# First attention of an encoder block on Trainium2: cumulated sums and value products one loop step later, with more softplus buffers

## The chip, the cores and the metric

The kernel runs as one program on the 8 cores of one Trainium2 chip. The metric is device time in microseconds of the slowest core. Each core takes half of the query rows of one of the four batch entries: a pair of cores shares one entry, and each computes keys and values for all 2048 positions and queries for its own 8 blocks of 128 rows.

## The reference

One residual block of a streaming encoder: two attentions side by side, an output projection, then a convolutional feed-forward part. The part that the change touches is the first of the attentions, the stick-breaking one (8 heads of 128, strictly causal, no softmax):

```
z = q @ k.T * D**-0.5
log_1m = where(mask, -softplus(z), 0)
after = reverse_cumsum(log_1m) - log_1m
a = where(mask, exp(log_sigmoid(z) + after), 0)
o = a @ v
```

The other attention is a latent one with softmax; its outputs and those of the first are normalized, joined and multiplied by `w_o`. The feed-forward part is `gelu(conv(h @ w_up_gate)) * conv(h @ w_up_val) @ w_down`.

## The kernel before

The program has stages that follow one another: A, norms, latents and the first head's q, k, v; B, the stick-breaking attention; C, the latent attention; then the output projection, the up-projection with convolution, and the down-projection. Only B is touched.

**Tiling in B.** The queries of a core are 4 slots of 260 columns (two blocks of 130: 128 rows and a halo of 2). Slot s needs 4, 8, 12 or 16 key blocks of 128. Two chains run side by side, one per PSUM bank: chain a is slot 3 (16 key blocks, last block first) and then slot 0 (4 blocks), chain b is slot 2 (12) and then slot 1 (8). One loop step t takes one key block of each chain, so a head has 20 steps and the loop 160 (t = 20 x head + head step). Blocks on the diagonal can be only 130 columns wide (`c_lo`) and get a mask added by a matmul with the identity (L841). A chain ends in head step 11 (slot 2), 15 (slot 3) and 19 (slots 0 and 1).

**The operations of a block t**, with the engine that does them:

- z(t), L838 and L841, TensorE: scores into banks 0 and 1
- EZ(t), L902, ScalarE: exp of the scores; 3 buffers
- SP(t), L924, ScalarE: ln(1 + EZ), the softplus, bf16; 2 buffers
- cumulate(t), L860, TensorE: adds the softplus, triangular matrix, into banks 2 and 3, which hold the running sum of each chain
- EC(t), L917, ScalarE: exp of that sum; 1 buffer
- complete(t), L851, TensorE: adds the rest of the block, so that the bank holds the whole sum of the block for the next one
- Am(t), L955, VectorE: EZ x EC, the weights; 2 buffers
- weigh(t), L871, TensorE: weights times values into banks 4 and 5. The first block of a chain overwrites the bank, and so waits until the chain before has been copied out.
- at a chain's end: output copy `ob` (L944, VectorE), scaled copy `oT_sb` (L947, VectorE), square `sqh` (L911, ScalarE)

**The order is written out by hand.** Each engine runs its queue in program order. In loop step t before the change:

- TensorE: z(t), projection matmuls of half step a, complete(t-2), cumulate(t-1), weigh(t-2), projection matmuls of half step b
- ScalarE: EZ(t), squares of a chain that ended in t-3, EC(t-1), SP(t)
- VectorE: evacuation of units that ended in half step a, output copies of a chain that ended in t-3, Am(t-1), evacuation of units that ended in half step b

**Projection units.** Between the attention matmuls stand those of the next head: K (4 units of 16 matmuls with 512 columns), Q (4 of 16 with 260), V (4 of 32 with 256, heads 0 to 5 only), and SS, the sum of squares of the head before. `unit_sched` spreads them by cost over the half steps; they alternate between banks 6 and 7. A unit is evacuated by VectorE (K: L807, Q: L810, V: L813). In head 7 the units are the first projections of the latent attention, in half steps 5a to 19a: SS, 16 value units, then 12 for q and k, one per half step. Worked out from `unit_sched`, these are the half steps in which a unit ends:

| heads | K | Q | V |
|---|---|---|---|
| 1 to 5 | 1b, 3b, 5a, 7b | 8b, 9b, 10a, 11a | 13a, 15a, 17a, 18b |
| 0 | 1b, 3b, 5b, 7a | 8a, 9a, 10a, 11a | 13a, 15a, 17a, 18b |
| 6 | 3a, 6a, 9a, 12b | 14a, 15b, 17a, 18b | none |

Step 19 of heads 0 to 6 has no projection matmuls. In half step 15a of heads 1 to 5 the unit's last 4 matmuls are followed by 5 of the next one. The first score matmul of a head waits for the evacuation of the last unit (`s_pje`). Stage C starts when both last output copies are done (`s_oc`).

The mask table `msk` has 5 rows of 264 columns, of which `MSB_COLS` names the columns in use: 0 to 2, 0 to 130, 0 to 132, and twice 130 to 260. It is loaded once by SyncE in stage A.

Of the kernel before, what the change touches and what calls it, by code (L numbers as in the profile page):

```python
# [7 lines left out]
F32 = mybir.dt.float32  # L8
BF16 = mybir.dt.bfloat16
# [9 lines left out]
CH = 260  # L19
# [12 lines left out]
SC_ML = 192 ** -0.5  # L32
NMS = 5
NMM = 5
# [63 lines left out]
def build_program():  # L98
# [537 lines left out]
    EZ = [AR.alloc(f"EZ{i}", [128, 2, CH], F32) for i in range(3)]  # L636
    SPt = [AR.alloc(f"SP{i}", [128, 2, CH], BF16) for i in range(2)]
    EC = AR.alloc("EC", [128, 2, CH], F32)
# [14 lines left out]
    qr = [AR.alloc("qr0", [128, 4, CHP], BF16)]  # L653
    AR.release("kT1", "vv1", "qT1", "msk", "sqh", "EZ0", "EZ1", "EZ2", "SP0", "SP1", "EC", "Am0", "Am1", "ob")
    oT_ml = AR.alloc("oT_ml", [128, 8, 4, CH], BF16)
# [172 lines left out]
    def b_pe():  # L828
        def z(t):
            h = t // 20  # L830
            if t % 20 == 0 and h > 0:
                last = unit_no[(h - 1, "V", 7 if h % 2 == 0 else 3)] if h < 7 else unit_no[(6, "Q", 3)]
                pe.wait_ge(s_pje, last + 1)
            if t >= 1:
                pe.wait_ge(s_ez, t)
            for c, (s, kb) in enumerate(pair_of(t)):
                mi, lo = msb_idx(s, kb), c_lo(s, kb)
                r = mm(PS(c, lo, CH), kT[h % 2][:, kb * 128:(kb + 1) * 128], qT[h % 2][:, s, lo:CH], start=True, stop=(mi is None))  # L838
                if mi is not None:
                    m0, m1 = MSB_COLS[mi]  # L840
                    r = mm(PS(c, m0, m1), cbf[:, IDB, :], msk[:, mi, m0:m1], start=False, stop=True)  # L841
            r.then_inc(s_z, 1)

        def complete(t):
            if t % 20 == 19:
                return
            pe.wait_ge(s_ec, t + 1)
            for c, (s, kb) in enumerate(pair_of(t)):
                if kb > 0:
                    lo = c_lo(s, kb)  # L850
                    r = mm(PS(2 + c, lo, CH), cbf[:, NCOM, :], SPt[t % 2][:, c, lo:CH], start=False, stop=True, skip_group_check=True)  # L851
            r.then_inc(s_cp, 1)

        def cumulate(t):
            pe.wait_ge(s_spl, t + 1)
            if t >= 1:
                pe.wait_ge(s_ec, t)
            for c, (s, kb) in enumerate(pair_of(t)):
                lo = c_lo(s, kb)
                r = mm(PS(2 + c, lo, CH), cbf[:, NTRI, :], SPt[t % 2][:, c, lo:CH], start=(kb == NKB[s] - 1), stop=True, skip_group_check=True)  # L860
            r.then_inc(s_c, 1)
# [15 lines left out]
        pe.wait_ge(s_cqn, 16)  # L877
        for t in range(NT + 2):
            if t < NT:
                z(t)  # L880
                for u, i in place.get(2 * t, []):
                    unit_mm(u, i)
            if 0 <= t - 2:
                complete(t - 2)
            if 0 <= t - 1 < NT:
                cumulate(t - 1)
            if 0 <= t - 2:
                weigh(t - 2)
            if t < NT:
# [3 lines left out]
    def b_act():  # L893
        act.wait_ge(s_cso, 4)
        act.wait_ge(s_cqn, 16)
        for t in range(NT + 3):
            if t < NT:
                lo = both_lo(t)
                act.wait_ge(s_z, t + 1)
                if t >= 3:  # L900
                    act.wait_ge(s_am, t - 2)
                act.activation(EZ[t % 3][:, :, lo:CH], psA[:, 0:2, lo:CH], AF.Exp).then_inc(s_ez, 1)  # L902
            e = t - 3
            if e >= 0:
                for c in completes(e):
# [5 lines left out]
                    act.activation(sqh[:, s, :], ob[:, c, :], AF.Square).then_inc(s_oq[c], 1)  # L911
            if 0 <= t - 1 < NT:
                act.wait_ge(s_c, t)
                if t >= 2:
                    act.wait_ge(s_am, t - 1)
                lo = both_lo(t - 1)
                act.activation(EC[:, :, lo:CH], psA[:, 2:4, lo:CH], AF.Exp).then_inc(s_ec, 1)  # L917
            if t < NT:
                act.wait_ge(s_ez, t + 1)
                if t >= 2:  # L920
                    act.wait_ge(s_cp, ncp[t - 1])
                    act.wait_ge(s_c, t - 1)
                lo = both_lo(t)
                act.activation(SPt[t % 2][:, :, lo:CH], EZ[t % 3][:, :, lo:CH], AF.Ln, bias=1.0).then_inc(s_spl, 1)  # L924

    def b_dve():
# [4 lines left out]

        for t in range(NT + 3):
            if t < NT:
                finished(2 * t)
            e = t - 3
            if e >= 0:
# [8 lines left out]
                for c in completes(e):  # L945
                    dve.wait_ge(s_oc[c], ends[e + 1][c])
                    dve.tensor_scalar(oT_sb[:, e // 20, pair_of(e)[c][0], :], ob[:, c, :], gp[:, GOSB + e // 20:GOSB + e // 20 + 1], None,  # L947
                                      ALU.mult).then_inc(s_oe[c], 1)
            i = t - 1
            if 0 <= i < NT:  # L950
# [3 lines left out]
                lo = both_lo(i)  # L954
                dve.tensor_tensor(Am[i % 2][:, :, lo:CH], EZ[i % 3][:, :, lo:CH], EC[:, :, lo:CH], ALU.mult).then_inc(s_am, 1)  # L955
            if e >= 0 and e % 20 == 19:
# [785 lines left out]
def _masks(r):  # L1742
    msb = np.zeros((128, NMS, CHP), dtype=np.float32)
    mml = np.zeros((128, NMM, CHP), dtype=np.float32)
    for s in (0, 1):
        qpos = _query_positions(r, s)
        valid = qpos >= 0
        for kb in range(NKB[s]):
            kpos = 128 * kb + np.arange(128)
            i = msb_idx(s, kb)  # L1750
            if i is not None:
                msb[:, i, 0:CH] = np.where(kpos[:, None] >= qpos[None, :], NEG, 0.0)
            i = mml_idx(s, kb)
# [82 lines left out]
```

## Time and profile before

| | us |
|---|---|
| median of 3 runs | 1866.88 |
| lowest and highest | 1865.94 and 1973.78 |
| the profiled execution | 1859.02 |
| its span on core 3, the slowest | 1858.0 |
| spans of the 8 cores | 1853.9 to 1858.0 |

The execution that was profiled took 1859.02 us; its span runs from the first to the last instruction of the slowest core. The mean granted TensorE clock of the cores is 0.989 to 0.994 of full speed. Of the span, stage B takes from 185.8 to 591.9 us: from its first score matmul to the first score matmul of stage C. In the rows, PE is TensorE, PEld its weight load, DVE VectorE, ACT ScalarE; L12 is line 12 of the kernel.

### The profile page before, as it was taken

To read this page: it belongs to the slowest core of one execution; us is meant where nothing else is said; L and a number is where in the kernel's file an instruction comes from. 1 tells how busy PE (TensorE), PEld (TensorE's weight loads), DVE (VectorE), ACT (ScalarE), POOL (GpSimd) and SP (SyncE) were. 2 spreads that over 40 slices of the span, in tenths; PEclk is the share of its full clock that TensorE was granted. 3 is DMA by queue.
4 is the path that set the end of the run, shared out by engine and by line. 5 is a ranking of instruction groups with operands and counts; after the bars stand their busy time and mean duration, and the time that the engine had idled before them with its cause. 6 is when DMAs were issued, how large, how long until landed. Compare 5 with 4: busy or idle time off the path is not lost.

```text
span 1858.0 us, 36997 instructions; the slowest of 8 cores (1853.9 to 1858.0 us)
## 1 busy us (share of the span) xinstructions
PE 1786.1 (96%) x13760; PEld 1288.1 (69%) x13760; DVE 806.9 (43%) x1136; ACT 727.9 (39%) x1241; POOL 108.7 (6%) x208
## 2 busy tenths in 40 slices
PE   6899999999988999899899999999999999999998
PEld 2558777777755888644488888888888885444443
DVE  6863344444446554366544444444444442101033
ACT  3532666666686666656522222222222221101021
POOL 0000000000000000000000000000000001000010
PEclk9999999999999999999999999999999999999999
DMA  9732212121122830154533343344334456644466
GB/s 232 207 65 35 35 24 36 23 35 25 24 34 43 130 49 9 43 159 144 136 69 69 74 87 69 69 80 81 69 70 85 75 92 127 123 80 79 80 156 196
DMA packets 41932, 154.08 MB, mean 83 GB/s; under 512 B 4736, under 2 KB 6160, under 8 KB 39312
## 3 DMA queue, kind: packets, MB, share of 16 engines
q0 software_dynamic: 29920, 105.40, 32.6%
q1 hardware_dynamic: 11840, 46.31, 7.5%
q8 instruction: 117, 1.92, 0.4%
q14 instruction: 55, 0.45, 0.1%
HBM read 231.91 MB, written 16.78 MB: 134 GB/s over the span
## 4 chain that ended last, share of the span: by engine, by line
PE 85%; DVE 5%; ACT 4%; issue 4%; DMA 1%; DVEq 0%; ACTq 0%; POOL 0%; SPq 0%; POOLq 0%
PE psB L1512 16%; PE psA L1512 16%; PE psA L1660 6%; PE psB L1660 6%; PE psB L780 5%; PE psB L785 4%; PE psB L782 2%; PE psB L1671 2%; PE psA L1671 2%; PE psB L1095 2%; PE psA L1117 2%; PE psB L1102 2%; PE psA L1118 2%; PE psA L341 2%; PE psA L838 2%
## 5 line engine op out<-in xcount | busy, mean ns | idle before, releaser
L1512 PE MATMUL psA<-h2T,wu 128*128 128x260 bf16 x2752 | 312.0, 274 | 0.0
L1512 PE MATMUL psB<-h2T,wu 128*128 128x260 bf16 x2752 | 312.0, 274 | 0.0
L1512 PEld LDWEIGHTS psA<-h2T,wu 128*128 128x128 bf16 x2752 | 268.8, 98 | 36.2
L1512 PEld LDWEIGHTS psB<-h2T,wu 128*128 128x128 bf16 x2752 | 268.8, 98 | 36.2
L955 DVE TENSOR_TENSOR Am<-EZ,EC 128x520 bf16<-128x520 f32 (+1 forms) x160 | 107.8, 674 | 197.6 <-ACT EC L917 196.8
L1523 ACT ACTIVATE A<-psB,gp_s 128x1040 f32<-128x1040 f32 x44 | 53.6, 1217 | 255.7 <-PE psB L1512 252.4
L1542 DVE SCALAR_TENSOR_TENSOR A<-psB,gp_s,A 128x1032 f32<-128x1032 f32 x44 | 56.9, 1293 | 187.2 <-ACT A L1523 187.2
L1523 ACT ACTIVATE A<-psA,gp_s 128x1040 f32<-128x1040 f32 x44 | 53.6, 1217 | 214.5 <-PE psA L1512 210.7
L917 ACT ACTIVATE EC<-psA 128x520 f32<-128x520 f32 (+1 forms) x160 | 92.9, 580 | 88.2 <-PE psA L860 87.4
L1660 PE MATMUL psA<-wdp,G 128*128 128x512 bf16 x528 | 119.2, 379 | 0.0
L1660 PE MATMUL psB<-wdp,G 128*128 128x512 bf16 x528 | 119.2, 379 | 0.0
L780 PE MATMUL psB<-xT,wk 128*128 128x512 bf16 x448 | 116.0, 378 | 1.5 <-DVE kT L807 1.5
L1542 DVE SCALAR_TENSOR_TENSOR A<-psA,gp_s,A 128x1032 f32<-128x1032 f32 x44 | 56.9, 1293 | 138.3 <-ACT A L1523 138.3
L1150 ACT ACTIVATE Pm<-psA 128x520 bf16<-128x520 f32 (+1 forms) x160 | 89.1, 557 | 62.9 <-PE psA L1118 40.8
L902 ACT ACTIVATE EZ<-psA 128x520 f32<-128x520 f32 (+1 forms) x160 | 92.9, 581 | 39.4 <-PE psA L841 19.0
L1679 ACT ACTIVATE junkF<-psA 128x512 bf16<-128x512 f32 x16 | 9.6, 597 | 239.0 <-PE psA L1660 207.8
L785 PE MATMUL psB<-wv,xT 128*128 128x256 bf16 x768 | 99.4, 272 | 0.0
L1691 DVE TENSOR_TENSOR y<-psA,gfp_b 128x512 f32<-128x512 f32 x12 | 8.3, 692 | 205.3 <-ACT junkF L1679 205.3
L924 ACT ACTIVATE SP<-EZ 128x520 bf16<-128x520 f32 (+1 forms) x160 | 97.0, 607 | 0.1
L1660 PEld LDWEIGHTS psB<-wdp,G 128*128 128x128 bf16 x528 | 51.7, 98 | 62.3
L1660 PEld LDWEIGHTS psA<-wdp,G 128*128 128x128 bf16 x528 | 51.7, 98 | 62.1
L1237 POOL DMA_DIRECT2D wu<-wup_p x88 | 46.5, 534 | 745.7 <-PE psB L1512 525.2
(249 smaller groups left out, 2720.5 us busy)
## 6 DMA issues: line engine op xcount, KB each, us to landing
wu<-wup_p POOLq DMA_DIRECT2D x88, 512.0 KB, 8.2
wdp<-wdn_p POOLq DMA_DIRECT2D x44, 512.0 KB, 5.3
xa<-x_p SPq DMA_DIRECT2D x32, 512.0 KB, 10.2
wo<-w_o POOLq DMA_DIRECT2D x4, 2048.0 KB, 18.6
xr<-x_own SPq DMA_DIRECT2D x8, 1024.0 KB, 7.1
x1s<-yv SPq DMA_DIRECT2D x8, 1024.0 KB, 4.7
out<-y SPq DMA_DIRECT2D x16, 384.0 KB, 4.1
wk<-wk_p POOLq DMA_DIRECT2D x8, 512.0 KB, 5.8
```

What stands on the lines that cost most here:

```text
L780: r = mm(PS(b, 0, 512), wk[:, i, :], xT[:, i, n * 512:(n + 1) * 512], start=(i == 0), stop=(i == 15))
L785: r = mm(PS(b, 256 * (i // 16), 256 * (i // 16) + 256), xT[:, k, t * 128:(t + 1) * 128], wv[:, k, :], start=(k == 0), stop=(k == 15))
L902: act.activation(EZ[t % 3][:, :, lo:CH], psA[:, 0:2, lo:CH], AF.Exp).then_inc(s_ez, 1)
L917: act.activation(EC[:, :, lo:CH], psA[:, 2:4, lo:CH], AF.Exp).then_inc(s_ec, 1)
L924: act.activation(SPt[t % 2][:, :, lo:CH], EZ[t % 3][:, :, lo:CH], AF.Ln, bias=1.0).then_inc(s_spl, 1)
L955: dve.tensor_tensor(Am[i % 2][:, :, lo:CH], EZ[i % 3][:, :, lo:CH], EC[:, :, lo:CH], ALU.mult).then_inc(s_am, 1)
L1150: act.activation(Pm[t % 3][:, :, lo:CH], psA[:, b:b + 2, lo:CH], AF.Exp, scale=SC_ML).then_inc(s_p, 1)
L1512: r = mm(PS(4 * hh + s, 0, CH), wu[i][hh][:, k, :], h2T[:, k, s, 0:CH], start=(k == 0), stop=(k == 15))
L1523: act.activation(A0[hh][:], PST(4 * hh)[:, :, 0:CH], AF.Identity, scale=gp[:, CW2 + col:CW2 + col + 1], bias=gp[:, CB + col:CB + col + 1]) ...
L1542: dve.scalar_tensor_tensor(A1[hh][:], U[:, :, 1:CH - 1], gp[:, CW1 + col:CW1 + col + 1], A0[hh][:, :, 2:CH], ALU.mult, ALU.add).then_inc(s ...
L1660: r = mm(PS(tb, 0, 512), G[:, c, tb * 128:(tb + 1) * 128], wdp[cc][:, q, :], start=(c == 0), stop=(c == NCT - 1))
L1671: r = mm(PS(tb, 0, 512), G[:, c, tb * 128:(tb + 1) * 128], wdp[c // 4][:, c % 4, :], start=(c == 0), stop=(c == NCT - 1))
```

## The change

In loop step t the attention work behind the softplus moves by one step: TensorE does complete(t-3), cumulate(t-2), weigh(t-3); ScalarE EC(t-2) and the squares of a chain that ended in t-4; VectorE the output copies of such a chain and Am(t-2). z, EZ, SP and the projection units stay where they are. The loops run one step further. EZ gets a fourth buffer and SP a third. To make room, the mask table keeps three rows, two of which hold two masks in different columns.

```diff
-NMS = 5
+NMS = 3
+MSB_ROW = [0, 1, 2, 0, 1]
...
-    SPt = [AR.alloc(f"SP{i}", [128, 2, CH], BF16) for i in range(2)]
+    SPt = [AR.alloc(f"SP{i}", [128, 2, CH], BF16) for i in range(3)]
+    EZ.append(AR.alloc("EZ3", [128, 2, CH], F32))
...
-                    r = mm(PS(c, m0, m1), cbf[:, IDB, :], msk[:, mi, m0:m1], start=False, stop=True)
+                    r = mm(PS(c, m0, m1), cbf[:, IDB, :], msk[:, MSB_ROW[mi], m0:m1], start=False, stop=True)
...
-        for t in range(NT + 2):
+        for t in range(NT + 3):
...
-            if 0 <= t - 2:
-                complete(t - 2)
-            if 0 <= t - 1 < NT:
-                cumulate(t - 1)
-            if 0 <= t - 2:
-                weigh(t - 2)
+            if 0 <= t - 3:
+                complete(t - 3)
+            if 0 <= t - 2 < NT:
+                cumulate(t - 2)
+            if 0 <= t - 3:
+                weigh(t - 3)
...
-                if t >= 3:
-                    act.wait_ge(s_am, t - 2)
-                act.activation(EZ[t % 3][:, :, lo:CH], psA[:, 0:2, lo:CH], AF.Exp).then_inc(s_ez, 1)
-            e = t - 3
+                if t >= 4:
+                    act.wait_ge(s_am, t - 3)
+                act.activation(EZ[t % 4][:, :, lo:CH], psA[:, 0:2, lo:CH], AF.Exp).then_inc(s_ez, 1)
+            e = t - 4
...
-            if 0 <= t - 1 < NT:
-                act.wait_ge(s_c, t)
-                if t >= 2:
-                    act.wait_ge(s_am, t - 1)
-                lo = both_lo(t - 1)
+            i = t - 2
+            if 0 <= i < NT:
+                act.wait_ge(s_c, i + 1)
+                if i >= 1:
+                    act.wait_ge(s_am, i)
+                lo = both_lo(i)
                 act.activation(EC[:, :, lo:CH], psA[:, 2:4, lo:CH], AF.Exp).then_inc(s_ec, 1)
...
-                if t >= 2:
-                    act.wait_ge(s_cp, ncp[t - 1])
-                    act.wait_ge(s_c, t - 1)
+                if t >= 3:
+                    act.wait_ge(s_cp, ncp[t - 2])
+                    act.wait_ge(s_c, t - 2)
...
     def b_dve():
...
-            e = t - 3
+            e = t - 4
...
-            i = t - 1
+            i = t - 2
...
-                dve.tensor_tensor(Am[i % 2][:, :, lo:CH], EZ[i % 3][:, :, lo:CH], EC[:, :, lo:CH], ALU.mult).then_inc(s_am, 1)
+                dve.tensor_tensor(Am[i % 2][:, :, lo:CH], EZ[i % 4][:, :, lo:CH], EC[:, :, lo:CH], ALU.mult).then_inc(s_am, 1)
...
-                msb[:, i, 0:CH] = np.where(kpos[:, None] >= qpos[None, :], NEG, 0.0)
+                m0, m1 = MSB_COLS[i]
+                msb[:, MSB_ROW[i], m0:m1] = np.where(kpos[:, None] >= qpos[None, m0:m1], NEG, 0.0)
```

## Rows read from the trace of the kernel before

**Rows 1.** The page: span, and TensorE's busy time, share and instructions.

```profile
span 1858.0 us, 36997 instructions; the slowest of 8 cores (1853.9 to 1858.0 us)
...
PE 1786.1 (96%) x13760; PEld 1288.1 (69%) x13760; DVE 806.9 (43%) x1136; ACT 727.9 (39%) x1241; POOL 108.7 (6%) x208
```

**Rows 2.** Windows: us, then busy time by engine, granted clock, DMA share, GB/s.

```profile
340.00:390.00 50.00, 49.14 (x410) 36.97 (x408) 21.29 (x41) 31.76 (x61) 1.06 (x2) 1.00 0.13 22
...
490.00:540.00 50.00, 48.57 (x408) 35.42 (x407) 24.37 (x46) 39.16 (x75) 0.00 (x0) 1.00 0.01 2
540.00:592.00 52.00, 40.27 (x306) 23.91 (x304) 36.35 (x72) 39.49 (x77) 5.95 (x11) 1.00 0.21 33
185.80:592.00 406.20, 388.63 (x3201) 286.30 (x3201) 189.03 (x353) 273.06 (x512) 14.38 (x27) 1.00 0.16 28
```

**Rows 3.** Waits, 185.8 to 592 us: us in total, times, longest.

```profile
ACT EC L917 <- PE psA L860: 87.4, 138, 1.4
...
PE psB L871 <- DVE ob L944: 2.7, 4, 1.3
...
PE psA L860 <- ACT SP L924: 2.4, 7, 0.8
PE psA L838 <- DVE vv L813: 2.3, 6, 0.4
```

**Rows 4.** Timeline of TensorE, head 2, step 15: start, us, what, wait before.

```profile
332.01 1.15 PE L785 MATMUL psB<-wv,xT 128*128 128x256 bf16 x9
...
333.16 0.39 PE L860 MATMUL psA<-SP,cbf_s 128*128 128x260 bf16 x2
333.39 0.33 PE L871 MATMUL psB<-Am,vv 128*128 128x260 bf16 x2
```

**Rows 5.** Timeline of VectorE, the same step.

```profile
332.79 0.69 DVE L813 CAST vv<-psB 128x512 bf16<-128x512 f32 x1 [0.30 <-PE psB L785]
```

**Rows 6.** Timeline of VectorE at the end of head 2.

```profile
342.36 0.70 DVE L955 TENSOR_TENSOR Am<-EZ,EC 128x520 bf16<-128x520 f32 x1 [1.20 <-ACT EC L917]
342.98 0.68 DVE L813 CAST vv<-psB 128x512 bf16<-128x512 f32 x1
```

**Rows 7.** Timeline of TensorE, head 6, step 14.

```profile
534.37 0.22 PE L871 MATMUL psB<-Am,vv 128*128 128x130 bf16 x1 [0.53 <-DVE ob L944]
```

**Rows 8.** Timeline of VectorE, the same step.

```profile
533.81 0.42 DVE L944 COPY ob<-psB 128x260 f32<-128x260 f32 x1
```

**Rows 9.** Timeline of TensorE, first scores of head 3 and of head 4.

```profile
343.92 0.22 PE L838 MATMUL psA<-qT,kT 128*128 128x130 bf16 x1 [0.38 <-DVE vv L813]
...
397.26 0.22 PE L838 MATMUL psA<-qT,kT 128*128 128x130 bf16 x1 [0.38 <-DVE vv L813]
```

**Rows 10.** Timeline of ScalarE in head 7, no units there.

```profile
553.88 0.60 ACT L917 ACTIVATE EC<-psA 128x520 f32<-128x520 f32 x1 [0.29 <-PE psA L860]
554.38 0.63 ACT L924 ACTIVATE SP<-EZ 128x520 bf16<-128x520 f32 x1
554.90 0.60 ACT L902 ACTIVATE EZ<-psA 128x520 f32<-128x520 f32 x1
555.80 0.60 ACT L917 ACTIVATE EC<-psA 128x520 f32<-128x520 f32 x1 [0.30 <-PE psA L860]
```

**Rows 11.** Timeline of TensorE, head 6, start of step 3.

```profile
509.82 0.27 PE L838 MATMUL psA<-qT,kT 128*128 128x260 bf16 x1
...
510.80 0.28 PE L851 MATMUL psA<-SP,cbf_s 128*128 128x130 bf16 x2
```

**Rows 12.** Timeline of TensorE in head 7, in the stretch of rows 10.

```profile
555.26 0.38 PE L860 MATMUL psA<-SP,cbf_s 128*128 128x260 bf16 x2 [0.25 <-ACT SP L924]
```

**Rows 13.** Timeline of TensorE, way out of stage B, first score of C.

```profile
588.19 0.38 PE L860 MATMUL psA<-SP,cbf_s 128*128 128x260 bf16 x2 [0.24 <-ACT SP L924]
...
590.35 0.38 PE L871 MATMUL psB<-Am,vv 128*128 128x260 bf16 x2 [1.53 <-DVE Am L955]
591.89 0.27 PE L1117 MATMUL psA<-qn,kn 128*128 128x260 bf16 x1 [1.15 <-DVE ob L944]
```

More of the change, by code:

```diff
@@ L653, in build_program @@
     qr = [AR.alloc("qr0", [128, 4, CHP], BF16)]
-    AR.release("kT1", "vv1", "qT1", "msk", "sqh", "EZ0", "EZ1", "EZ2", "SP0", "SP1", "EC", "Am0", "Am1", "ob")
+    AR.release("kT1", "vv1", "qT1", "msk", "sqh", "EZ0", "EZ1", "EZ2", "EZ3", "SP0", "SP1", "SP2", "EC", "Am0", "Am1", "ob")
     oT_ml = AR.alloc("oT_ml", [128, 8, 4, CH], BF16)
@@ L850, in complete @@
                     lo = c_lo(s, kb)
-                    r = mm(PS(2 + c, lo, CH), cbf[:, NCOM, :], SPt[t % 2][:, c, lo:CH], start=False, stop=True, skip_group_check=True)
+                    r = mm(PS(2 + c, lo, CH), cbf[:, NCOM, :], SPt[t % 3][:, c, lo:CH], start=False, stop=True, skip_group_check=True)
             r.then_inc(s_cp, 1)
@@ L859, in cumulate @@
                 lo = c_lo(s, kb)
-                r = mm(PS(2 + c, lo, CH), cbf[:, NTRI, :], SPt[t % 2][:, c, lo:CH], start=(kb == NKB[s] - 1), stop=True, skip_group_check=True)
+                r = mm(PS(2 + c, lo, CH), cbf[:, NTRI, :], SPt[t % 3][:, c, lo:CH], start=(kb == NKB[s] - 1), stop=True, skip_group_check=True)
             r.then_inc(s_c, 1)
@@ L895, in b_act @@
         act.wait_ge(s_cqn, 16)
-        for t in range(NT + 3):
+        for t in range(NT + 4):
             if t < NT:
@@ L919, in b_act @@
                 act.wait_ge(s_ez, t + 1)
-                if t >= 2:
-                    act.wait_ge(s_cp, ncp[t - 1])
-                    act.wait_ge(s_c, t - 1)
+                if t >= 3:
+                    act.wait_ge(s_cp, ncp[t - 2])
+                    act.wait_ge(s_c, t - 2)
                 lo = both_lo(t)
-                act.activation(SPt[t % 2][:, :, lo:CH], EZ[t % 3][:, :, lo:CH], AF.Ln, bias=1.0).then_inc(s_spl, 1)
+                act.activation(SPt[t % 3][:, :, lo:CH], EZ[t % 4][:, :, lo:CH], AF.Ln, bias=1.0).then_inc(s_spl, 1)
     def b_dve():
@@ L930, in finished @@
                     unit_evac(u)
-        for t in range(NT + 3):
+        for t in range(NT + 4):
             if t < NT:
                 finished(2 * t)
-            e = t - 3
+            e = t - 4
             if e >= 0:
```

## The prediction

> **What bounds the kernel now.** I read the page's busy shares first [rows 1]: TensorE is busy for 96% of the span, so the change can only act where TensorE waits. The whole change lies in the first attention, from 185.8 to 592 us of the span. The table by stretches [rows 2] splits it: in the middle heads TensorE is busy 49.14 of 50 us, in the stretch of head 6 48.57 of 50, and only in the last one (head 7 and the way out) 40.27 of 52. Over the whole stage it is idle 406.20 - 388.63 = 17.6 us, and 11.7 of these are in that last stretch. The granted clock is 1.00 (2.4 GHz) in all of them.
>
> Then the waits of the same stage [rows 3]. ScalarE waits 87.4 us for the cumulated sums (L860) and VectorE far longer for ScalarE, but neither sets the pace while TensorE is full. What the change relaxes is L860's wait for the softplus: 2.4 us in 7 waits. TensorE's other waits are for copies by VectorE: 2.7 us for the output copy L944, 2.3 us for the value copy L813.
>
> **What the change relaxes.** In loop step t TensorE now issues complete(t-3), cumulate(t-2), weigh(t-3); ScalarE EZ(t), EC(t-2), SP(t); VectorE Am(t-2); the output copy and its square go with step t-4. Written against each other, every wait between these keeps its distance except one: cumulate(t-2) needs the softplus of two steps ago, where cumulate(t-1) needed that of one step ago. EC still waits for a cumulate of its own loop step, complete for an EC of the step before, EZ for an Am two loop steps back; the fourth EZ and third SP buffer only keep these distances. So the gain is bounded by the waits behind SP. The packed mask table leaves the matmuls alone; its load is smaller and ends long before use: nothing.
>
> **What it moves.** All of that work slides by one loop step against the projection units, which stay. So for each place where TensorE is close to VectorE I ask what it meets one step later. weigh of a chain's first block waits for the copy of the chain before (ob, L944), and in VectorE's order that copy stands behind the evacuation of a unit that ended in half step a of the same loop step, or in half step b of the step before.
>
> *Head step 15 of heads 0 to 5.* The copy of block 11 was in head step 14, where no unit ends. In 15a a value unit ends after four of nine matmuls (nine from 332.01, [rows 4]). Its evacuation runs from 332.79 for 0.69 us [rows 5]; VectorE starts its next instruction about 0.08 before the end of the last (342.36 + 0.70, then 342.98, [rows 6]), so at 333.40, and the copy takes 0.42 [rows 8], to 333.82. TensorE would be at the second weigh matmul at 333.50 (L871 at 333.39 plus one 0.11 matmul). A matmul held by an output copy starts 0.14 after its end (533.81 + 0.42 = 534.23, then 534.37, [rows 7, 8]). So it starts at 333.96: 0.46 late. Six heads: **+2.8**. Lower bound 0 (VectorE does it sooner), upper 0.53, the one such wait in head 6 [rows 7], six times 3.2.
>
> *Head step 19 of heads 0 to 5.* The copy of block 15 moves from step 18 to 19. Step 19 has no units, so TensorE reaches weigh within 0.8 us, while VectorE still has the last value unit in hand: its evacuation 342.98 to 343.66 [rows 6]. So far that held up the next head's first score matmul until 343.92 [rows 9]. Now the copy follows, 343.6 to 344.0; weigh starts at about 344.12, takes 0.16, and the scores start at 344.27: 0.35 later. Then ScalarE's square (about 0.4, as long as the copy) and EC (0.60, [rows 10]) can only start after the copy: EC ends near 345.0, Am (0.70) near 345.87, and the next weigh, due at 345.75, starts at 346.01: another 0.26. Six times 0.61: **+3.7**. Lower bound 6 x 0 (if weigh hides wholly in the wait that is there), upper 6 x 1.0, if the second wait is as long as the 0.7 us by which the square delays EC.
>
> *Head 6.* Its projection units are spread thinner. The one wait there of 0.53 us [rows 7] stood in step 14, where a query unit ends in 14a; in 15a none ends: **-0.6** (0 to -0.7). But the two copies of the head before move from step 2 to 3, and in 3a a key unit ends: evacuation 0.68 and two copies, against some 1.25 us of TensorE work from the start of the step (two scores with their masks and three key matmuls 0.98, 509.82 to 510.80, [rows 11], and two narrow pairs): the unit's last matmul is the first of the three and ends at about 0.7, the evacuation runs from 0.85 to 1.53, copies to 2.2, weigh near 2.1 to 2.3: 0.9 late, and 0.3 more through the two squares before the next EC. **+1.2** (0 to 1.5).
>
> *Head 7* has no units in its first five steps and there the relaxed wait does bind. One step takes 555.80 - 553.88 = 1.92 us [rows 10], with L860 released by SP at 555.26 [rows 12]; ScalarE alone needs EC, SP, EZ at 0.50, 0.52 and about 0.5, and idles 0.30. The gain is at most 0.38 a step over six steps, -2.3. Against it stand two output copies and the narrow blocks, in which Am and not SP holds weigh, and the output copy that now falls into the last, unit-free step of head 6 as above (0.25 late). I take **-0.8** (0 to -2.3). From step 5 to 13 VectorE has two evacuations and an Am each step, three starts of 0.62 (342.36 to 342.98, [rows 6]), 1.86 us: no less than what a step takes without them, and without a softplus in it. Only some two SP waits of 0.25 [rows 12] go: **-0.5** (0 to -1.5).
>
> *Both ends.* At the start one step's complete, cumulate and weigh is not yet due: three pairs of 0.22 (333.16 to 333.39, [rows 4]), out of the part where TensorE is full: **-0.65** (0 to -0.7). At the end one more round follows the last scores: EC 0.14 + 0.60, 0.15 until complete (0.22), cumulate 0.39, in all 1.50, less 0.4 for L860's wait at 588.19 and its idle lead [rows 13], which SP no longer causes: **+1.1** (0.7 to 1.5). Nothing of the next attention can cover it: its first score matmul waits for the last output copy (591.89, [rows 13]).
>
> **The sum.** 2.8 + 3.7 + 1.2 - 0.6 - 0.8 - 0.5 - 0.65 + 1.1 = +6.3 us. The profiled execution has 1859.0 us (span 1858.0), the median of the runs is 1866.9; the difference belongs to the execution, not to the stage, so I forecast 1865.3 for a profiled one and **1873.2** as median. From the lows of all terms to the highs: -4.5 to +12.2.
>
> The Trainium skill (Perfetto Trace Analysis, Optimization Strategy) says that a gap that repeats on the engine that should be saturated can mean too few buffers for the next tile. By that rule more EZ and SP buffers should pay; here the wait that repeats once in each head is for L813 (2.3 us in 6, [rows 3]), which no new buffer touches; by the rule's reading the sum would lose its positive terms and come to about -2.5 us.
>
> **The rivals.** (a) *The copies stay hidden.* VectorE idles about 1 us before most of its work, so it might be early where I have it late; then the terms at 15, 19 and step 3 are zero and the rest stands: -2.55 + 1.1 = -1.4, with the existing waits shortened at most 0.16 us a head more, -2.4: **1864.5**. For it: rows 3 show only four waits for L944 so far. Against: the arithmetic from rows 4 to 8 is direct. (b) *TensorE's busy time hides waits.* A head takes 397.26 - 343.92 = 53.34 us [rows 9], where its columns (120,670 by the loops of the code) at 2.4 GHz are 50.3. If the relaxed wait sits in half of these 3 us in six heads, -9: **1858**. Against: the 9 value matmuls of rows 4 take 0.98 us for 9 x 0.107, so there is no room inside the runs. The Trainium skill (Perfetto Trace Analysis, Identifying the Most-Contended Engine) would judge by the share of weight loads rather than by busy matmuls; PEld is busy 286.3 of 406.2 us here, and by that the stage has slack and this rival gains. (c) *ScalarE does not catch up* (the other side): after step 19 it is some 0.6 us behind; it regains only its idle time per step, which is 0.3 us in heads 6 and 7. If the lag lasts three steps at 0.3 us at seven head changes, +6.3 more: **1879.5**. It decides once ScalarE's idle time per step is under about 0.3 us; the 87.4 us over 138 waits, 0.63 each, speak against it in heads 0 to 5. (d) *The clock falls* to 1.2 GHz in a stretch with more waits: to lose 37 us TensorE would need some 70 us at that level. The last stretch has 11.7 us idle at a granted 1.00 [rows 2], so hardly.
>
> **How the numbers follow.** My forecast, +3 to +10: 0.60 (1870 to 1877). (a) 0.22, (b) 0.07, (c) 0.10, (d) 0.01. The range over (a) to most of (c), leaving out (b), (d) and some of (c): 1863 to 1880. About 2% (37 us) is what a measurement of this kernel can tell from no change, and only (d) or something unseen reaches it: faster 0.01, same 0.98, slower 0.01.
>
> **What would show it.** After the change: waits of L871 for L944 grown from 4 to about 17; in head step 15 of heads 0 to 5 one of about 0.4 us at the second weigh matmul; at head changes the wait of L838 for L813 gone and one of L871 for L944 in its place; waits of L860 for L924 nearly gone; a head of 54.4 us instead of 53.34; the first steps of head 7 without SP waits and near 1.6 us each; the way out 1.1 us longer. If heads 0 to 5 still take 53.3 us each, the two largest terms are wrong.

## The result and the profile after

| | before | after |
|---|---|---|
| median, same chip | 1867.93 us | 1871.68 us |
| ratio of times | | 1.0025 (95%: 1.0018 to 1.0033) |
| the profiled execution | 1859.02 us | 1871.94 us |
| span of core 3 | 1858.0 us | 1862.1 us |
| first attention on core 3, first score to first score of the next stage | 406.03 us | 411.36 us |

The change costs 0.25%, about 4.7 us; the forecast was +6.3. The ratios and intervals here and below go by the fast runs, 9 of 13 before and 11 of 13 after (in the others one die or both took 6 to 16% longer at a lower granted clock), the medians of the table by all of them, and so these are only 3.75 us apart. The profiled execution of before is none of those 13 runs, whose lowest is 1865.94. In the profiled execution of after, the cores of die 1 have a lower mean granted clock than those of die 0 (0.983 against 0.990), so its longest core, 1870.8 us, can't be set against before. Core 3 can: its mean clock is 0.992 against 0.994. All readings below are of core 3, 1858.0 us before and 1862.1 after: +4.1. Its stage is typical: on the eight cores the first attention takes 405.98 to 406.09 us before and 410.95 to 411.71 after. In the rows of after, 2 to 3 has been added to the line numbers: scores L840, mask L843, complete L853, cumulate L862, weigh L873, EC L920, output copy L947, product L958, value evacuation L815.

Windows of after, with columns as in [rows 2] (the last two end at 596, in place of 592, and the last begins at the stage's first score):

```profile
340.00:390.00 50.00, 48.51 (x404) 36.27 (x402) 21.60 (x41) 32.01 (x61) 1.06 (x2) 1.00 0.14 23
490.00:540.00 50.00, 47.42 (x392) 34.54 (x389) 23.42 (x43) 37.48 (x71) 0.00 (x0) 1.00 0.01 2
540.00:596.00 56.00, 45.53 (x348) 28.11 (x346) 38.35 (x74) 43.47 (x83) 5.95 (x11) 0.96 0.23 39
185.30:596.00 410.70, 390.12 (x3199) 286.83 (x3199) 188.22 (x350) 273.89 (x510) 14.38 (x27) 0.99 0.17 28
```

TensorE now idles 1.5 us of 50 in the middle heads (0.9 before) and 2.6 of 50 around head 6 (1.4 before). The granted clock, 1.00 before in all stretches, is 0.96 in the third, which holds head 7 and the way out.

Waits of the stage after the change:

```profile
ACT EC L920 <- PE psA L862: 80.8, 125, 1.4
...
PE psB L873 <- DVE ob L947: 10.9, 17, 1.0
...
PE psB L873 <- DVE Am L958: 3.2, 7, 1.3
```

What was to be relaxed is gone: TensorE has no wait for the softplus any more (2.4 us in [rows 3]), nor one of a head's first score for the value evacuation (2.3 us). In their place stand 17 waits of weigh for the output copy, 10.9 us, where there were 4 with 2.7, and 7 waits of weigh for Am, 3.2 us.

**Where it arises.** I took the start of the score matmuls of every loop step, counted from the stage's first, in both traces. The differences (after less before, us) at chosen steps, as head.step:

| 0.5 | 0.16 | 1.5 | 2.5 | 3.5 | 4.5 | 5.5 | 6.5 | 6.14 | 6.15 | 6.19 | 7.18 | 7.19 | next stage |
|---|---|---|---|---|---|---|---|---|---|---|---|---|---|
| -0.66 | -0.15 | 0.23 | 0.92 | 1.51 | 2.23 | 2.90 | 4.98 | 5.09 | 4.40 | 4.32 | 3.36 | 2.64 | 5.33 |

They rise by 0.6 to 0.7 in each of heads 1 to 4, by 2.1 between 5.5 and 6.5, fall in heads 6 and 7, and jump by 1.97 from 7.18 to the next stage. From the last scores (7.19) the jump is 2.69, and between 7.18 and 7.19 the difference falls by 0.72: a wait for an output copy stood ahead of the last scores before and stands behind them now (see the way out). The stage of after starts 0.5 us earlier in its trace (185.4 against 185.9), so it ends 4.84 later. The output projection starts 5.9 us later than before (791.3 against 785.4) and the up-projection 4.1 (940.0 against 935.9), which is the difference of the spans.

**Head step 15**, TensorE and then VectorE of after, head 2, answering [rows 4, 5]:

```profile
333.14 0.33 PE L853 MATMUL psA<-SP,cbf_s 128*128 128x260 bf16 x2
333.31 0.33 PE L862 MATMUL psA<-SP,cbf_s 128*128 128x260 bf16 x2
333.48 0.27 PE L873 MATMUL psB<-Am,vv 128*128 128x260 bf16 x1
334.10 0.22 PE L873 MATMUL psB<-Am,vv 128*128 128x130 bf16 x1 [0.35 <-DVE ob L947]
```

```profile
332.93 0.69 DVE L815 CAST vv<-psB 128x512 bf16<-128x512 f32 x1 [0.36 <-PE psB L787]
333.54 0.42 DVE L947 COPY ob<-psB 128x260 f32<-128x260 f32 x1
```

The evacuation comes first, the copy starts 0.08 before its end and ends at 333.96, and the second weigh matmul starts 0.14 later. Between head steps 14 and 16 the difference to before grows by 0.35 in head 0 and by 0.45 to 0.47 in the five others: 2.65 in all.

**The head change**, TensorE and VectorE of after, from head 2 to 3, answering [rows 6, 9]:

```profile
343.53 0.33 PE L862 MATMUL psA<-SP,cbf_s 128*128 128x130 bf16 x2
344.75 0.33 PE L873 MATMUL psB<-Am,vv 128*128 128x130 bf16 x2 [0.89 <-DVE ob L947]
345.07 0.22 PE L840 MATMUL psA<-qT,kT 128*128 128x130 bf16 x1
```

```profile
343.59 0.69 DVE L815 CAST vv<-psB 128x512 bf16<-128x512 f32 x1
344.19 0.42 DVE L947 COPY ob<-psB 128x260 f32<-128x260 f32 x1
```

The evacuation that used to hold the first score matmul by 0.38 now holds the copy, and the copy holds weigh, 0.89 us. The scores follow 0.32 behind weigh.

**Head 6, step 3**, VectorE and TensorE of after, with two copies behind a key evacuation:

```profile
514.49 0.69 DVE L809 CAST kT<-psB 128x512 bf16<-128x512 f32 x1 [0.24 <-PE psB L782]
515.10 0.76 DVE L947 COPY ob<-psB 128x260 f32<-128x260 f32 x2
```

```profile
515.66 0.55 PE L873 MATMUL psB<-Am,vv 128*128 128x130 bf16 x2 [0.69 <-DVE ob L947]
```

**A wait of before that vanished.** Head 2 of before: ScalarE and VectorE, the product of block 8, and TensorE in its head step 10:

```profile
316.91 0.60 ACT L917 ACTIVATE EC<-psA 128x520 f32<-128x520 f32 x1 [0.73 <-PE psA L860]
318.03 0.70 DVE L955 TENSOR_TENSOR Am<-EZ,EC 128x520 bf16<-128x520 f32 x1 [2.09 <-ACT EC L917]
318.65 0.42 DVE L810 TENSOR_SCALAR qT<-psB 128x260 bf16<-128x260 f32 x1
319.26 0.43 DVE L810 TENSOR_SCALAR qT<-psB 128x260 bf16<-128x260 f32 x1 [0.19 <-PE psB L782]
```

```profile
319.33 0.27 PE L782 MATMUL psB<-xO,wq 128*128 128x260 bf16 x1 [0.24 <-DVE qT L810]
```

Elsewhere an idle VectorE starts a product of this width 0.75 to 0.78 us after EC starts (narrow ones 0.5 to 0.6); here EC starts at 316.91 and the product at 318.03, some 0.35 late, with nothing in the trace to wait for. The query evacuation behind it is late too, and TensorE waits for its bank. It happens so in block 8 of each of heads 1 to 5, and in block 10 of head 6. After the change a product is late only in block 6 of head 0, 10 of head 6 and 9 of head 7, and between head steps 10 and 11 the difference falls by 0.36, 0.45, 0.34, 0.39 and 0.19 in heads 1 to 5: 1.73 in all, a gain that I had not foreseen.

**The way out**, TensorE of before at head step 18, then of after from head step 19 on, answering [rows 13]:

```profile
584.59 0.33 PE L871 MATMUL psB<-Am,vv 128*128 128x130 bf16 x2 [1.31 <-DVE ob L944]
```

```profile
589.56 0.33 PE L873 MATMUL psB<-Am,vv 128*128 128x130 bf16 x2 [0.95 <-DVE ob L947]
590.62 0.33 PE L853 MATMUL psA<-SP,cbf_s 128*128 128x130 bf16 x2 [0.73 <-ACT EC L920]
...
591.49 0.48 PE L873 MATMUL psB<-Am,vv 128*128 128x130 bf16 x2 [0.24 <-DVE Am L958]
592.19 0.59 PE L853 MATMUL psA<-SP,cbf_s 128*128 128x260 bf16 x2 [0.21 <-ACT EC L920]
592.58 0.64 PE L862 MATMUL psA<-SP,cbf_s 128*128 128x260 bf16 x2
...
594.99 0.59 PE L873 MATMUL psB<-Am,vv 128*128 128x260 bf16 x2 [1.33 <-DVE Am L958]
596.73 0.37 PE L1120 MATMUL psA<-qn,kn 128*128 128x260 bf16 x1 [1.15 <-DVE ob L947]
```

The last scores start at 585.25 before and at 587.40 after, so that the first wait is ahead of them and the second behind. Two matmuls of 260 columns take 0.59 to 0.64 us from 592.19 on and 0.38 in [rows 13]. Windows of after, and of before, say why (the granted clock is the third number from the end):

```profile
588.00:590.00 2.00, 0.94 (x8) 0.38 (x5) 1.77 (x4) 1.03 (x3) 0.36 (x1) 1.00 0.00 0
590.00:592.00 2.00, 1.12 (x6) 0.39 (x6) 0.70 (x1) 1.56 (x3) 2.00 (x4) 0.88 0.00 0
592.00:594.00 2.00, 1.47 (x6) 0.54 (x6) 0.70 (x1) 0.65 (x2) 0.20 (x1) 0.50 0.70 119
...
598.00:600.00 2.00, 2.00 (x11) 1.42 (x10) 0.43 (x1) 0.87 (x2) 0.00 (x0) 0.50 1.03 158
600.00:602.00 2.00, 2.00 (x10) 1.16 (x9) 0.43 (x1) 0.80 (x2) 0.00 (x0) 0.56 1.02 150
602.00:604.00 2.00, 2.00 (x18) 1.56 (x17) 0.84 (x2) 0.61 (x1) 0.00 (x0) 1.00 0.95 141
```

```profile
590.00:592.00 2.00, 0.49 (x4) 0.26 (x4) 1.23 (x5) 0.44 (x2) 0.69 (x1) 1.00 0.47 70
592.00:594.00 2.00, 2.00 (x11) 1.42 (x10) 0.69 (x4) 0.92 (x2) 0.00 (x0) 0.51 1.02 174
594.00:596.00 2.00, 2.00 (x13) 1.39 (x12) 0.63 (x2) 0.60 (x1) 0.00 (x0) 0.64 1.05 152
596.00:598.00 2.00, 2.00 (x17) 1.47 (x16) 0.69 (x1) 0.92 (x2) 0.00 (x0) 1.00 1.03 139
```

Behind a stretch with idle time the clock is at 1.2 GHz. Before, that begins with the next attention and lasts 3.4 us, on all eight cores; after, with one more sparse step, it goes from 591.5 to 601.8 on core 3 (the shares of the windows at either end), ten us, the last step of the old stage and the start of the new. Five of the eight cores have 10.2 us of it, from 5.0 to 5.6 us ahead of the next stage's first score; the three others have 6.8 us, from 1.8 to 2.6 us ahead of it.

### The profile page after: what moved, and what is told of

Its sections match the earlier page's. It is cut to its first block, busy times and chain, and to the rows that moved or that the text cites. A ratio compares the mean times of both kernels' runs of the same rounds, so it can differ in the third digit from the quotient of the medians.

```text
span 1870.8 us, 36994 instructions; the slowest of 8 cores (1858.4 to 1870.8 us)
## 1 busy us (share of the span) xinstructions
PE 1800.3 (96%) x13760; PEld 1294.0 (69%) x13760; DVE 806.7 (43%) x1136; ACT 729.3 (39%) x1241; POOL 108.6 (6%) x208
## 3 DMA queue, kind: packets, MB, share of 16 engines
q8 instruction: 117, 1.92, 0.4%
## 4 chain that ended last, share of the span: by engine, by line
PE 90%; DVE 4%; issue 2%; ACT 2%; DMA 1%; DVEq 0%; ACTq 0%; POOL 0%; SPq 0%; POOLq 0%
PE psB L1515 16%; PE psA L1515 16%; PE psB L1663 6%; PE psA L1663 6%; PE psB L782 5%; PE psB L787 4%; PE psB L784 3%; PE psB L1674 2%; PE psA L1674 2%; PE psA L1120 2%; PE psB L1098 2%; PE psB L1105 2%; PE psA L1121 2%; PE psA L1287 2%; PE psA L1289 2%
## 5 line engine op out<-in xcount | busy, mean ns | idle before, releaser
L958 DVE TENSOR_TENSOR Am<-EZ,EC 128x520 bf16<-128x520 f32 (+1 forms) x160 | 107.7, 673 | 197.4 <-ACT EC L920 196.2
L920 ACT ACTIVATE EC<-psA 128x520 f32<-128x520 f32 (+1 forms) x160 | 92.7, 579 | 82.6 <-PE psA L862 81.6
```

Of the source, the lines that this page charges most:

```text
L958: dve.tensor_tensor(Am[i % 2][:, :, lo:CH], EZ[i % 4][:, :, lo:CH], EC[:, :, lo:CH], ALU.mult).then_inc(s_am, 1)
```

## The experiments

Theory: the loss comes from output copies that VectorE holds behind an evacuation (step 15, head change, 6.3) and from the way out; buffers and mask play no part. Rivals: the buffers or the later cumulated sums cost something themselves; ScalarE's lateness does; the copies cost nothing where they seem to. Ratios are to the kernel before on the same chip, stage times are those of core 3 (before 406.03, after 411.36).

**Buffers and mask alone** (e1_buffers): the changed kernel with the loop steps of before.

```diff
-            if 0 <= t - 3:
-                complete(t - 3)
+            if 0 <= t - 2:
+                complete(t - 2)
... (cumulate, weigh, EC, squares, copies and Am one loop step back as well)
```

> The kernel before with four EZ buffers, three softplus buffers and the mask table in three rows, but with the old loop steps. My theory, that all of the difference comes from the steps that moved: same as before, ratio 1.000 within 0.001, first attention 406.0 us from its first score matmul to that of the next attention, a middle head 53.3 us. Rival, that the buffers or the smaller table themselves pay or cost something (memory placement, earlier exp): more than 1 us apart from before, or a head that is not 53.3 us.

Measured: 1.0003 (0.9992 to 1.0013), stage 406.16; no difference over 0.40 anywhere on core 3. Without the moved steps the buffers and the packed mask change the time by no more than the interval allows. Three other cores read as core 3 does (406.04 to 406.06); the stage of cores 0, 1, 4 and 6 is 406.95 to 407.09, and these have 6.8 us at 1.2 GHz in the first steps of head 7. Two cores of f5_moved and three of g2_six, which have the buffers of before, show the same 6.8 us, so the added buffers aren't needed for it.

**The copies ahead of the evacuation** (e2_swap): the changed kernel, with VectorE's order in a loop step turned round.

```diff
-            if t < NT:
-                finished(2 * t)
             e = t - 4
             if e >= 0:
                 ... (output copies and scaled copies)
+            if t < NT:
+                finished(2 * t)
             i = t - 2
```

> The changed kernel, but VectorE makes the output copies of a finished chain ahead of the evacuation of half step a. My theory, that in head step 15 the copy stands behind a value unit's evacuation: the gap of 0.45 us there goes in each of heads 0 to 5 (2.7 us), as does the one in step 3 of head 6 (0.9 us); the gap at the change of heads stays, since there the evacuation of half step 18b is ahead of the copy. In all 3 to 4 us faster than the changed kernel, ratio to before about 1.0005. Rival, that the copy is late for another reason (the product before it on VectorE, or the weighting that it waits for): the gaps stay, ratio 1.0025.

Measured: 1.0003 (0.9992 to 1.0014), stage 405.82, 5.5 us less than after, where I had expected 3 to 4. TensorE and VectorE of this kernel, head 2, step 15:

```profile
331.52 0.33 PE L873 MATMUL psB<-Am,vv 128*128 128x260 bf16 x2
```

```profile
330.54 0.42 DVE L945 COPY ob<-psB 128x260 f32<-128x260 f32 x1
331.07 0.35 DVE L948 TENSOR_SCALAR oT_sb<-ob,gp_s 128x260 bf16<-128x260 f32 x1
331.34 0.68 DVE L815 CAST vv<-psB 128x512 bf16<-128x512 f32 x1
```

The copy starts behind the product, the evacuation after it, and both weigh matmuls run without a wait; from 0.14 to 0.16 the difference to before falls by 0.06 instead of rising by 0.34. The stall at 6.3 is gone too: from 6.3 to 6.4 the difference rises by 0.03 instead of 0.95. A gain that I had not expected is on the way out, where from 7.18 to the next stage it rises by 1.04 instead of 1.97, as the output copy no longer stands behind two evacuations. The head change stays: its evacuation is of a unit of step 18 and precedes the copy in this order too. That is most of what is left of the waits of weigh:

```profile
PE psB L873 <- DVE ob L945: 7.3, 10, 0.9
```

**The copies earlier still** (e3_early): one loop step sooner, behind Am and ahead of the evacuation of half step b.

```diff
-            e = t - 4
-            if e >= 0:
-                ... (output copies and scaled copies)
             i = t - 2
             ... (Am)
+            f = t - 3
+            if f >= 0:
+                ... (the same copies, of block f)
```

> The changed kernel, but VectorE makes the output copies one loop step sooner, right behind the product of that step and ahead of the evacuation of half step b. My theory: all gaps behind output copies in heads 0 to 6 go, those in step 15 (2.7 us), at the changes of heads (about 0.4 to 0.6 us each, 3 us in all) and in step 3 of head 6 (0.9 us); since the value unit's evacuation at the change of heads now ends later, some 0.3 us per head come back. 5 to 7 us faster than the changed kernel, ratio to before 0.999 to 1.000. Rival, that the copies only hide another wait: less than 2 us.

Measured: 0.9998 (0.9987 to 1.0010), stage 406.23, 5.1 less than after. Step 15 and 6.3 are repaired as in the last one, but heads 1 to 4 lengthen more: from 1.5 to 5.5 the difference rises by 1.41, against 0.55 with e2_swap. I had expected the head change to be repaired here as well. The waits of TensorE show why it isn't:

```profile
PE psA L840 <- DVE vv L815: 5.3, 6, 1.0
...
PE psB L873 <- DVE ob L955: 2.7, 8, 0.6
```

At the head change the copy now pushes back the value evacuation of step 18, and the next head's first score waits for that, 5.3 us in 6 where it was 2.3 [rows 3]. One of the two comes first in each order tried, and at the head change copy first costs more. Over the whole kernel the intervals of e2_swap and e3_early can't tell them apart.

**TensorE kept busy on the way out** (e4_filler): the changed kernel with 18 spare matmuls into an unused bank in the last loop steps; their results are not used.

```diff
+        FILL = {NT - 1: (4, 3), NT: (0, 2), NT + 1: (0, 0), NT + 2: (5, 4)}
+        def keep_busy(n):
+            ...
+            for q in range(n):
+                mm(PS(6 + len(units) % 2, 0, 512), cbf[:, IDB, :], krT[:, 0:512], start=True, stop=True)
```

> The changed kernel with 18 more matmuls of 512 columns into an unused bank in its last four loop steps; their results are used nowhere. My theory, that the longer and emptier way out lets TensorE's clock fall to 1.2 GHz from about 591 to 601 us of the span (3 us in the kernel before) and that this costs 2 to 3 us: the stretch runs at 2.4 GHz, the first weighting of the next attention starts 2 to 3 us sooner, ratio to before about 1.001. Rival, that the start of the next attention is bound by something else, or that the lower clock is covered: the clock stays up but the time does not change, 1.0025.

Measured: 1.0011 (1.0000 to 1.0022). Windows of this kernel:

```profile
590.00:592.00 2.00, 1.66 (x12) 0.65 (x9) 0.70 (x1) 1.56 (x4) 2.00 (x4) 1.00 0.44 41
592.00:594.00 2.00, 1.77 (x11) 0.77 (x10) 0.79 (x2) 0.77 (x2) 0.31 (x1) 1.00 1.01 164
594.00:596.00 2.00, 1.89 (x9) 0.61 (x7) 1.23 (x3) 0.04 (x1) 0.00 (x0) 1.00 1.03 150
```

The clock stays at 2.4 GHz there, on all eight cores. From the last score to the next stage's first it takes 8.81 us instead of 9.33, and the next stage's first value product comes 413.5 us after the stage's first score instead of 416.45: in the changed kernel the low clock costs 0.5 us in the way out and 2.4 behind it. Not all of this is the change's: from the next stage's first score to that value product it takes 2.64 us with spare matmuls, 5.09 in after, and 4.31 in the kernel before, whose 3.4 us at 1.2 GHz lie there.

**Both repairs on the changed kernel** (f2_swap_fill): the turned order and 14 spare matmuls (the expectation says 16).

> The changed kernel with both repairs: output copies ahead of the evacuation of half step a, and 16 spare matmuls of 512 columns on the way out, whose results are used nowhere. If the two costs are separate, their gains add: 4 us by the first, 2.6 by the second, so 6 to 7 us faster than the changed kernel and ratio to before 0.999. If they are one cost seen twice (the shorter wait already keeps the clock up), no more than the first alone, 1.0003.

Measured: 0.9978 (0.9948 to 1.0008), stage 406.05. The interval is too wide to show whether the gains add. By the trace they do in large part: the next stage's first value product comes 7.8 us sooner after the stage's first score than in after, against 6.5 by the order alone and 2.9 by the spare matmuls alone. From the last score to the next stage's first it takes 8.21 us, and weigh's wait of 0.95 for the output copy is 0.39.

**The later steps only where they pay** (f3_local): two steps behind only from loop step 130 to 146, elsewhere one; both repairs, with 12 spare matmuls (the expectations of this kernel, of the next and of g1_all say eight; all three have 12).

```diff
+    def lag(t):
+        return 2 if 130 <= t < 147 else 1
```

> The moved steps only where the softplus wait binds: the old loop steps up to step 129, the later ones from step 130 (head 6) to 146, the old ones again to the end; output copies ahead of the evacuation of half step a; eight spare matmuls on the way out, whose results are used nowhere. My theory: the first five heads take what they take before, head 7 loses about 1 us up to its step 6, the way out keeps its old length. Against the next kernel (the same without moved steps) 0.5 to 1.5 us faster; ratio to before about 0.998. Rival, that the moved steps gain by their start and their freedom in all heads: then this one gains nothing over the next.

Measured: 0.9979 (0.9970 to 0.9988), stage 404.56. The gain of the later steps is there, from 6.5 (+0.32) to 7.7 (-1.90), where the next kernel stands at -0.17, but going back to one step loses 1.8 of it at once (7.8 stands at -0.12).

**The steps of before with both repairs** (f4_lag1): as f3_local, with a lag of 1 throughout.

```diff
+    def lag(t):
+        return 1
```

> As the kernel before it in this list, but with the old loop steps throughout: four EZ and three softplus buffers, output copies ahead of the evacuation of half step a, and eight spare matmuls on the way out. The two repairs alone: the gap of 0.7 us in step 14 of head 6 and the waits of 0.6 and 1.3 us in steps 14 and 18 of head 7 shrink by 1.5 to 2 us in all, the clock on the way out gives 1.5 us; ratio to before 0.998 to 0.9985. If it is no slower than the moved versions, moving the steps is worth nothing here. Rival: the moved steps alone give the gain, and this stays at 1.000.

Measured: 0.9981 (0.9971 to 0.9990), stage 404.72. The same as with the local lag: what is gained is due to the repairs. The difference to before falls by 0.47 from 6.14 to 6.15, by 0.36 from 7.14 to 7.15 and by 0.60 from 7.18 to 7.19, where TensorE's waits for output copies shrink from 0.53, 0.62 and 1.31 us to none, 0.27 and 0.71.

**The late product** (f5_moved, g2_six): the kernel before with 12, or 6, waits that are long fulfilled at the head of VectorE's part of the stage, and nothing else.

```diff
+        for _ in range(12):
+            dve.wait_ge(s_gp, 16)
         for t in range(NT + 3):
```

> The kernel before with 12 more waits in VectorE's instruction stream at the start of the first attention, all for a semaphore long reached, so that nothing else changes but the position of the later instructions. In the kernel before one product of VectorE (block 8 of heads 1 to 5) starts 0.36 us late with nothing to wait for, and TensorE then waits 0.4 us for a query evacuation. If the place of instructions in the stream makes it: the late product is elsewhere or gone, those heads take 53.0 instead of 53.34 us, up to 2 us faster than before. If it belongs to the work of that step: it stays at block 8 of each head, ratio 1.000.

> The kernel before with 6 instead of 12 such waits ahead of VectorE's loop. Theory (lateness by position: every wait put in front moves the late product earlier in the head by as many instructions, and 12 moved it by two blocks): 6 waits move it by about one block, to block 7 of heads 1 to 5. Rival (the 12 waits worked by their time or by a changed phase of the engines, not by their count): the late product either stays in block 8 or is gone altogether.

Measured: with 12, 0.9997 (0.9987 to 1.0007), stage 404.88; with 6, stage 404.57 in one run, too few for a ratio. ScalarE and VectorE of f5_moved, and VectorE of g2_six, head 2:

```profile
309.80 0.60 ACT L917 ACTIVATE EC<-psA 128x520 f32<-128x520 f32 x1 [0.71 <-PE psA L860]
310.93 0.70 DVE L957 TENSOR_TENSOR Am<-EZ,EC 128x520 bf16<-128x520 f32 x1 [2.27 <-ACT EC L917]
```

```profile
313.59 0.70 DVE L957 TENSOR_TENSOR Am<-EZ,EC 128x520 bf16<-128x520 f32 x1 [1.93 <-ACT EC L917]
```

These are the late products, by 0.35 us as before, now of block 6 and of block 7 in each of heads 1 to 5. Six instructions move it by one block, twelve by two: it belongs to a place in VectorE's sequence of instructions. In both the wait of TensorE for qT at head step 10 is gone and heads 1 to 5 are each 0.35 us shorter, -1.8 at head 6.

The records of VectorE's instruction stream that the timelines leave out, its waits, narrow the place down. Counted from 0 over all its instructions in the trace, numbers 443, 571, 699, 827 and 955, exactly 128 apart, start 0.42 to 0.44 us behind the one ahead of them, in all twelve traces and on all eight cores; between the two waits ahead of a product it is 0.07 as a rule. From block 8 of one head to block 8 of the next there are just 128 instructions, so the late one keeps its place from head to head. In before it is the wait L953 ahead of the product. In after it is the wait L811 ahead of a query evacuation, passed while VectorE is still in a product, and so it costs nothing. A packet of 8,192 bytes on the instruction queue q14 starts 0.65 to 0.91 us behind each of the five in before, but 2.1 to 2.7 us in g2_six; that the two belong together isn't shown.

The ratio of f5_moved shows 0.0003 of the 0.0006 that its stage gains; its interval holds both.

**All together** (g1_all): f4_lag1 with the 12 waits.

> Attention work at its old loop steps with the extra buffers, output copies ahead of the value evacuation and 8 spare matmuls on the way out (as f4_lag1, 0.9981, stage 404.7 us), plus 12 waits that are long fulfilled at the head of VectorE's instructions of stage B (as f5_moved). Theory (the late product belongs to a position among VectorE's instructions and costs TensorE 0.36 us a head only where it falls on block 8): the late products leave block 8 of heads 1 to 5 for block 6, head length 53.0 us, stage about 403.2 us, ratio about 0.997. Rival (both repairs use the same slack, so they don't add): stage stays at 404.7 us, 0.998.

Measured: 1855.9 and 1855.4 us, the two of its six runs that the ratio goes by, against a median of 1860.0 of before beside it (0.9977), stage 403.38. The stage gains 1.34 on f4_lag1, so on core 3 the three repairs add; the expected 0.997 is near, but two runs give no interval.

## Why the prediction came out as it did

**The fill** (-0.65): -0.66. Right.

**Step 15** (+2.8): +2.65, by the mechanism as told, 0.46 in heads 1 to 5 and 0.35 in head 0. Right, and e2_swap takes it away.

**The head change** (+3.7, 0.61 each): from head step 5 to the next head's, the difference rises in heads 1 to 4 by 0.69, 0.59, 0.72 and 0.67. Less step 15 (0.46) and plus the query wait that vanished (0.36, 0.45, 0.34, 0.39) that leaves 0.59, 0.58, 0.60 and 0.60. The size is right, the split isn't: I had 0.35 for the scores and 0.26 for the next weigh, the rows show the scores some 0.53 later (1.64 at 3.0 against 1.10, the lateness that VectorE's evacuation already had) and the next weigh (346.69) without a wait. My 0.16 from weigh to the scores was 0.32.

**Head 6**: from 5.5 to 6.5 +2.08, of it +0.47 of step 15 and -0.19 of the query wait, so 1.80 for the head change and step 3, where I had 0.61 + 1.2. The wait in step 14 went: -0.69 (I had -0.6). Right.

**Head 7** (-0.8 and -0.5): from 6.19 to 7.18 -0.96. The first term is wrong: from 6.19 to 7.5 the difference falls by 0.18 only, as it first rises to 4.89 at 7.1; in the last step of head 6 weigh waits 0.83 us for the output copy, for which I had 0.25. The second is right: from 7.5 to 7.13 it falls by 0.55. ScalarE of after, two steps there:

```profile
557.25 0.60 ACT L920 ACTIVATE EC<-psA 128x520 f32<-128x520 f32 x1
...
558.82 0.60 ACT L920 ACTIVATE EC<-psA 128x520 f32<-128x520 f32 x1
```

One step takes 1.57 us where it took 1.92 [rows 10], as forecast, but that gain is what the copies of the head before eat.

**The way out** (+1.1, from the last scores): +2.69, or +1.97 from 7.18. This term was mis-sized. Two things in it I had not counted. e4_filler, without the low clock, takes 0.5 us less from the last scores, and f2_swap_fill, which also copies ahead of the evacuations, another 0.6 (8.21): the wait of 0.95 for the output copy, which stood ahead of the last scores before. What is left, 8.21 against 6.64, is 1.57, the 1.50 of my one more round; the 0.4 that I took off it for the wait of L860 was not gained, as weigh waits 0.24 for Am and complete 0.21 for EC in its place (591.49 and 592.19). Of the clock, my sum took every duration at 2.4 GHz because the stretch of [rows 2] had a granted 1.00; a 52 us window doesn't reach the fall just behind it. One more sparse round goes along with a fall inside the stage. I gave rival (d) 0.01 because I asked only whether it could cost 37 us, not whether it could cost three.

**Missed altogether**: the late product, -1.73, in a wait of before for L810 that stood in no row of mine. Without it the stage would have grown by some 7.1 us. That the total came out near is partly luck: the late product (1.73 less) against the way out (0.87 more from 7.18 on) makes most of the distance between +6.3 and the stage's +5.3. From there to +4.1 of the span, 0.5 is the earlier start of the stage in the trace of after and 0.7 is absorbed behind it.

**The sum by these pieces**: -0.66 + 2.65 + 2.9 (five head changes) + 1.80 - 1.73 - 0.66 (6.5 to 6.19) - 0.96 + 1.97 = 5.3, the stage's difference.

**The rivals**: (a), copies stay hidden, is refuted by 17 waits of 10.9 us. (b), softplus waits hidden in busy time, too: heads 0 to 5 gained nothing that the late product doesn't explain. (c): the next weigh has no wait, ScalarE catches up within a step.

The rule that I had weighed, that of the Trainium skill (Perfetto Trace Analysis, Optimization Strategy) on gaps that repeat on the engine that should be full as a sign of too few buffers, does not fit here: with the buffers alone the ratio is 1.0003. Of the clock, the Trainium skill (TensorE: Matmul & The Clock Gate, Part 1) says that a gate halves TensorE's rate by how busy it has been; the windows of after, 0.50 behind a sparse stretch, and of e4_filler, 1.00 with spare matmuls in it, agree.

## What to carry over

When work is moved against other work in hand-written queues, check each wait at its new place for what the serving engine has just ahead of it there: the wait that was relaxed here was worth 2.4 us, those that were met 10.9. The order within VectorE's step (e2_swap) decided over 5.5 us of the stage, the number of buffers over nothing that could be measured. Where a stage thins out, look at the granted clock in windows of 2 us on both sides of its end, not over the whole stage: in the changed kernel the low clock cost 2.9 us up to the next stage's first value product, of which the kernel before already paid 1.7 behind its stage, and spare matmuls gave them back. The version with the old steps and both repairs runs at 0.9981, and moving the steps adds nothing to it that could be measured. And before a gain of a few tenths of a microsecond in each round is credited to an edit, look whether the edit has only shifted VectorE's late instruction.

## What was not expected of the hardware

- In heads 1 to 5 every 128th instruction of VectorE, its waits counted, starts some 0.35 us late, with nothing to wait for in the trace (0.42 us between two waits instead of 0.07). 6 instructions more move the late product by one block, 12 by two. On block 8 it costs TensorE 0.36 us a head, on blocks 6 and 7 nothing. What VectorE does there is open.
- On core 3 of after TensorE's clock falls to 1.2 GHz at 591.5, behind idle times of 0.95 and 0.73 us (it was busy 0.94 and 1.12 of 2 us in the windows from 588 to 592), and stays there for ten us, the last four of them with TensorE busy throughout. On three cores it is 6.8 us.
